# Hybrid decoder step on one core: convolution taps, sigmoids and projection filler moved within a head group

### What is the reference?

```python
proj = h @ W['w_in'][l]
qa, fa, ia, ga, qb, kb, vb, uc, gl = jnp.split(proj, _split_points(), axis=-1)
qa = jax.nn.silu(qa).reshape(Bn, T, A_HEADS, A_DK)
log_f = jax.nn.log_sigmoid(ff)
ka = -jnp.expm1(log_f)
...
b = jnp.cumsum(gc, axis=2)
decay = jnp.exp(jnp.where(tri[:, :, None], diff, -jnp.inf))
att = jnp.einsum('bhtd,bhsd,bhtsd->bhts', qc, kc, decay)
o = jnp.einsum('bhts,bhsv->bhtv', att, vc) + jnp.einsum('bhtd,bhdv->bhtv', qc * jnp.exp(b), S)
...
oa = _rmsnorm(oa.astype(dt), W['a_norm'][l]) * jax.nn.silu(ga.reshape(Bn, T, A_HEADS, A_DV))
...
u = ua * jax.nn.sigmoid(ug)
c = _causal_dwconv(u_full, W['conv_w'][l], W['conv_b'][l])
```

### What was edited?

- Taps: three run at attention's end, one each behind the second, third and fourth level, four after k's decay product; ten ran behind the first five levels before.
- The three sigmoids run on ScalarE at step 17 of the attention part, into the tiles of the group's keys, values and f; the q and gate products follow on VectorE before it waits for the attention's last results.
- The filler is counted in K steps: one each before and after the last value product, two after the turn of i, two between the last two level products and two behind them; the other places keep four.
- The tiles of ug and fT change places in memory, two semaphores are merged into others, and a wait within VectorE's chain now goes over the decay semaphore.

```diff
-LATE_TAPS = (2, 2, 2, 2, 2, 0, 0)
+MID_TAPS, LATE_TAPS, END_TAPS = 3, (0, 1, 1, 1, 0, 0, 0), 4
...
             def group(p, more):
-                def half(jj, h):
-
+                at = [0]
+
+                def fill(n):
+                    a = at[0]
+                    at[0] += n
+                    jj = A_UNITS + a // KD
+                    assert a // KD == (a + n - 1) // KD
                     if jj < units(more):
-                        unit_part(PRE + jj, p, range(4 * h, 4 * h + 4))
-
-                def half_b(s):
-                    half(A_UNITS + s // 2, s % 2)
+                        unit_part(PRE + jj, p, range(a % KD, a % KD + n))
...
+                    if s == 18:
+                        fill(1)
                     if s >= 4 and s % 2 == 0:
                         values(p, s // 2 - 2)
...
+                fill(1)
                 staged.wait(pe, p, 3)
                 at_ready.wait(pe, p, 16)
                 o_read.wait(pe, p, 8)
                 turn9(iT, 5).then_inc(ia_turned.sem, 1)
-                half_b(0)
+                fill(2)
                 qk_ready.wait(pe, p, 1)
                 va_staged.wait(pe, p, 1)
                 level_product(p, 0, kk, qA, 3, True)
-                half_b(1)
+                fill(4)
                 for j in range(NL):
...
-                    if j < 5:
-                        half_b(2 + j)
-                half_b(7)
+                    if j < 6:
+                        fill(4 if j < 5 else 2)
+                fill(2)
                 kd_ready.wait(pe, p, 1)
...
+                    if s == 17:
+                        staged.wait(act, p, A_UNITS - 1)
+                        kv_stored.wait(act, p, 32)
+                        z_ready.wait(act, p, NSET)
+                        act.activation(kT[:, :], qA[:, :], ACT.Sigmoid)
+                        act.activation(vT[:, :], gA[:, :], ACT.Sigmoid)
+                        b_ready.wait(act, p, 1)
+                        act.activation(fT[:, :], fT[:, :], ACT.Sigmoid, scale=-1.0).then_inc(sig_ready.sem, 1)
+                        lnexp()
...
-                act.activation(A(B_W[0], T), qA[:, :], ACT.Sigmoid)
-                act.activation(A(B_KK, T), fT[:, :], ACT.Sigmoid, scale=-1.0).then_inc(sig_ready.sem, 1)
-                act.activation(A(B_W[1], T), gA[:, :], ACT.Sigmoid).then_inc(g_sig.sem, 1)
-                lnexp()
...
+                sig_ready.wait(dve, p, 1)
+                dve.tensor_tensor(qA[:, :], qA[:, :], kT[:, :], ALU.mult)
+                dve.tensor_tensor(gA[:, :], gA[:, :], vT[:, :], ALU.mult).then_inc(qk_ready.sem, 1)
+                for _ in range(MID_TAPS):
+                    tap()
                 a_ready.wait(dve, p, 16)
...
-                sig_ready.wait(dve, p, 1)
-                dve.tensor_tensor(qA[:, :], qA[:, :], w0, ALU.mult).then_inc(qk_ready.sem, 1)
-                b_ready.wait(dve, p, 1)
...
                 diff(0)
-                g_sig.wait(dve, p, 1)
-                dve.tensor_tensor(gA[:, :], gA[:, :], w1, ALU.mult)
...
-                assert taps[0] == CW
                 merge(NL)
                 dk_exp.wait(dve, p, 1)
                 dve.tensor_tensor(A(B_KD, T), A(B_KD, T), kk, ALU.mult).then_inc(kd_ready.sem, 1)
+                for _ in range(END_TAPS):
+                    tap()
+                assert taps[0] == CW
```

More of the change, by code:

```diff
@@ L92 @@
 AT_AT = (A_AT, A_AT + 512) * 4 + (A_AT, A_KS) * 4
-B_T1, B_B, B_D, B_W, B_KK, B_ATT, B_QB, B_KD = 0, 1056, 2112, (3168, 4224), 5280, 6336, 7392, 8448
+B_T1, B_B, B_D, B_W, B_ATT, B_QB, B_KD = 0, 1056, 2112, (3168, 4224), 6336, 7392, 8448
 B_VA, B_KDT, B_S0, B_O, B_OSQ, B_RS = 9504, 10656, 11808, 12832, 13888, 14944
@@ L171, in build @@
         vT = sb("vT", [P, T], F32, s2)
-        fT = sb("fT", [P, T], F32, s2)
+        ug = sb("ug", [P, T], F32, s2)
         qA = sb("qA", [P, T], F32, s2)
@@ L176, in build @@
         ua = sb("ua", [P, T], F32, s2)
-        ug = sb("ug", [P, T], F32, s2)
+        fT = sb("fT", [P, T], F32, s2)
         ar = sb("arena", [P, ARENA], F32, s2)
@@ L303, in build @@
         t1_ready = S("f_log", 1)
-        sig_ready, g_sig = S("sigmoids", 1), S("gate_sigmoid", 1)
+        sig_ready = S("sigmoids", 1)
         ia_turned, va_staged = S("ia_turned", 1), S("va_staged", 1)
-        b_ready, eb_ready, qb_ready = S("decay_sum", 1), S("decay_exp", 1), S("q_decayed", 1)
+        b_ready, eb_ready, qb_ready = S("decay_then_its_sum", 2), S("decay_exp", 1), S("q_decayed", 1)
         qk_ready = S("q_gated", 1)
@@ L697, in group @@
                     kv_stored.wait(sp, NH - 1, 32)
-                    b_ready.wait(sp, NH - 1, 1)
-                    sig_ready.wait(sp, NH - 1, 1)
+                    b_ready.wait(sp, NH - 1, 2)
+                    qk_ready.wait(sp, NH - 1, 1)
                     sp.dma_start(bf[:, :, :], dr["ob_d"].rearrange("(k p) t -> p k t", p=P)).then_inc(of_in[0], 16)
@@ L1056, in _ @@
             wb = [A(o, T) for o in B_W]
-            kk, att, qbt, kd = A(B_KK, T), A(B_ATT, T), A(B_QB, T), A(B_KD, T)
+            kk, att, qbt, kd = fT[:, :], A(B_ATT, T), A(B_QB, T), A(B_KD, T)
             va = A(B_VA, 9 * P).rearrange("p (n d) -> p n d", n=9)
@@ L1141, in group @@
                 turn9(kd, 3).then_inc(kd_turned.sem, 1)
-                half_b(8)
+                fill(4)
                 kdt_staged.wait(pe, p, 1)
@@ L1152, in group @@
                 mm.then_inc(um_done.sem, 1)
-                half_b(9)
+                fill(4)
                 s_ready.wait(pe, p, 1)
@@ L1168, in group @@
                 if more:
-                    half_b(10)
+                    fill(4)
                 else:
@@ L1177, in group @@
                 if more:
-                    half_b(11)
+                    fill(4)
                 else:
@@ L1552, in group @@
                 act.activation(A(B_VA + 1024, P, slice(0, SM)), ps[0:SM, 7, 0:P], ACT.Copy).then_inc(va_staged.sem, 1)
-                b_ready.wait(act, p, 1)
+                b_ready.wait(act, p, 2)
                 act.activation(A(B_QB, T), ua[:, :], ACT.Exp).then_inc(eb_ready.sem, 1)
@@ L1999, in group @@
                         t1_ready.wait(dve, p, 1)
-                        ch.link(dve.scalar_tensor_tensor(ua[:, :], fT[:, :], 0.0, ug[:, :], ALU.min, ALU.subtract))
+                        dve.scalar_tensor_tensor(ua[:, :], fT[:, :], 0.0, ug[:, :], ALU.min, ALU.subtract)\
+                            .then_inc(b_ready.sem, 1)
                     if s == 16:
+                        b_ready.wait(dve, p, 1)
                         dve.tensor_tensor_scan(ua[:, :], keep[:, :], ua[:, :], 0.0, ALU.mult, ALU.add)\
@@ L2014, in group @@
                 os_done.wait(dve, p, 1)
-                Bt, Dt, w0, w1 = ua[:, :], A(B_D, T), A(B_W[0], T), A(B_W[1], T)
-                kk, att, qbt = A(B_KK, T), A(B_ATT, T), A(B_QB, T)
-                sig_ready.wait(dve, p, 1)
-                dve.tensor_tensor(qA[:, :], qA[:, :], w0, ALU.mult).then_inc(qk_ready.sem, 1)
-                b_ready.wait(dve, p, 1)
+                Bt, Dt = ua[:, :], A(B_D, T)
+                kk, att, qbt = fT[:, :], A(B_ATT, T), A(B_QB, T)
+                b_ready.wait(dve, p, 2)
                 def blocks(ap, size):
@@ L2508 @@
 BRANCH = (1, 0, 2)
-CHAIN_V = 99
+CHAIN_V = 98
 _PARAMS = ("g_pre_mix", "g_post_mix", "g_pre_ffn", "g_post_ffn")
```

### What did one profiled run look like?

The page is one execution under the profiler, slowest core; times in us unless marked ns, Lnnn a source line. Parts: engine busy times, 40 slices in busy tenths (PEclk is TensorE's granted clock), DMA queues, the critical chain, the costliest instruction groups (busy, mean ns, idle before and its releaser), DMA issues.

```text
span 2001.5 us, 34002 instructions
## 1 busy us (share of the span) xinstructions
PE 1907.0 (95%) x13428; PEld 1831.9 (92%) x13428; DVE 1464.8 (73%) x1650; ACT 835.1 (42%) x1266; POOL 689.8 (34%) x428
## 2 busy tenths in 40 slices
PE   7999999999999999999999999899999998999997
PEld 7998989989888898989999999798999998999996
DVE  5788765888378692887846752798877878678877
ACT  5347313463235622365134431564544443433332
POOL 3322212221222221222223334145545444545475
PEclk9999999999999999999999999999999999999999
DMA  5221214112141211412274434134444454444234
GB/s 175 68 95 33 67 56 131 43 43 65 57 132 43 74 44 48 131 35 73 87 231 129 130 96 155 64 109 160 136 156 140 141 186 148 162 156 140 87 98 173
DMA packets 215869, 215.03 MB, mean 107 GB/s; under 512 B 18850, under 2 KB 168994, under 8 KB 215714
## 3 DMA queue, kind: packets, MB, share of 16 engines
q1 hardware_dynamic: 215714, 212.86, 32.8%
HBM read 148.81 MB, written 64.01 MB: 106 GB/s over the span
## 4 chain that ended last, share of the span: by engine, by line
PE 71%; DVE 15%; ACT 4%; issue 4%; DMA 3%; POOL 1%; SPq 1%; DVEq 0%; POOLq 0%; ACTq 0%
PE psum L598 36%; PE psum L1294 23%; PE psum L1013 2%; DVE arena L1963 2%; PE psum L436 1%; DVE arena L2047 1%; PE psum L992 1%; PE psum L1003 1%; PE psum L1046 1%; PE psum L1070 1%; ACT gate_logits L1393 1%; DVE arena L2031 1%; DVE arena L2083 1%; DVE arena L2082 1%; DVE arena L2032 1%
## 5 line engine op out<-in xcount | busy, mean ns | idle before, releaser
L598 PE MATMUL psum<-h_hi,w_hi 128*128 128x352 f32 x1644 | 367.5, 332 | 23.3 <-DVE h_lo L1880 12.2
L598 PE MATMUL psum<-h_hi,w_lo 128*128 128x352 f32 x1548 | 335.0, 324 | 0.0
L598 PE MATMUL psum<-h_lo,w_hi 128*128 128x352 f32 x1548 | 334.6, 324 | 0.0
L410 POOL CAST w_hi<-w_raw 128x1024 fp32r<-128x1024 f32 x60 | 73.6, 1227 | 742.6 <-PE psum L598 736.7
L598 PEld LDWEIGHTS psum<-h_hi,w_hi 128*128 128x128 f32 x1644 | 275.7, 190 | 42.5 <-issue 24.1
L598 PEld LDWEIGHTS psum<-h_hi,w_lo 128*128 128x128 f32 x1548 | 266.5, 189 | 0.0
L598 PEld LDWEIGHTS psum<-h_lo,w_hi 128*128 128x128 f32 x1548 | 264.4, 189 | 0.0
L1963 DVE SCALAR_TENSOR_TENSOR arena<-arena,conv_w_now 128x1024 f32<-128x1024 f32 x120 | 164.9, 1374 | 2.6
L412 POOL TENSOR_TENSOR w_lo<-w_raw,w_hi 128x1024 fp32r<-128x1024 f32 x60 | 164.3, 2739 | 4.8
L1476 ACT ACTIVATE arena<-psum 128x128 f32<-128x128 f32 (+7 forms) x64 | 41.5, 649 | 137.9 <-PE psum L1003 137.9
L1996 DVE TENSOR_TENSOR_SCAN arena<-arena 128x128 f32<-128x128 f32 (+7 forms) x64 | 92.6, 1448 | 2.2
(11 more groups left out here) (431 smaller groups left out, 4911.4 us busy)
## 6 DMA issues: line engine op xcount, KB each, us to landing
w_raw<-in_w_in SPq DMA_DIRECT2D x60, 512.0 KB, 3.9
w_raw<-in_w_ff SPq DMA_DIRECT2D x80, 256.0 KB, 3.9
hid_d<-h_lo_plain SPq DMA_DIRECT2D x14, 1056.0 KB, 4.2
g_d<-gate_logits SPq DMA_DIRECT2D x24, 528.0 KB, 2.7
gates<-g_d SPq DMA_DIRECT2D x24, 528.0 KB, 3.6
x_again<-hid_d SPq DMA_DIRECT2D x46, 264.0 KB, 3.5
h_lo_plain<-hid_d SPq DMA_DIRECT2D x36, 264.0 KB, 2.9
h_hi_plain<-in_w_ff SPq DMA_DIRECT2D x36, 256.0 KB, 6.0
```

The lines of the kernel that those rows point to most:

```text
L410: pool.tensor_copy(wh[:, s, :, :], raw[:, s, :, :]).then_inc(w_hi_set, 1)
L598: mm = pe.matmul(ps[:, b0 + g, 0:GW], w[:, k, :], x[:, k, g * GW:(g + 1) * GW], start=(k == 0 and w is w_hi and x is xh), stop=(k == kt - ...
```

### What were the times without the change?

| what | value |
|---|---|
| median of 3 runs | 2000.66 us (1998.54 to 2003.85) |
| profiled execution, its own time | 2003.33 us |
| its span | 2001.5 us |
| TensorE matmul busy | 1907.0 us, 95% |
| VectorE busy | 1464.8 us, 73% |
| ScalarE busy | 835.1 us, 42% |
| GpSimd busy | 689.8 us, 34% |
| granted TensorE clock, mean | 0.99 of full speed |
| convolution taps (line 1963) | 120 recorded, 164.9 us, mean 1374 ns |
| units' products (line 598), hi*hi | 1644 matmuls, 367.5 us, mean 332 ns |

### Did it help?

The changed kernel takes 1983.36 us (median of four executions, 1974.29 to 1983.99) beside 2002.26 us for the kernel before (four executions, 1998.54 to 2004.15): 0.99 times as long, 95% interval 0.9885 to 0.9916. The span of the profiled execution falls from 2001.5 to 1981.9 us.

The account below looks back on a forecast made before the run. TensorE bounds the kernel, 95% of the span at full granted clock; 18 us of closed gaps less some 3 us of new waits give 15 us, so 1985 us, range 1978 to 1994.

Parts of the forecast that it names:

- 18 us of closed TensorE gaps: In the four head groups, waits of level products and last value product close: about four thirds of 13.8 us.
- 3 us of new waits: In the four head groups, some 3 us of waits the change adds, taken off the 18 us.
- The gross sum: Closed TensorE waits in four groups, near 18 us, before some 3 us of new waits come off.
- 13.8 us: First three groups: level products wait 4.8, 3.1 and 2.1 us for VectorE, last value product 3.8 for ScalarE's copy.
- The 0.3 us it feared at the turn of k's product: Ahead of the turn of k, two K steps instead of four may show 0.3 us of wait.
- The sigmoid block: On ScalarE, 5.8 us in a 5.19 us hole: next copy about 0.6 us later, covered by TensorE's weight products.
- The rival: Sigmoid block delays last attention copies by 5.8 us: TensorE loses 23 us against 15 won, near 2009; slower had chance 0.05.
- The forecast's 1.37 us per tap: On VectorE, length of each tap moved into the idle holes at attention's end and behind the last level.

### Why was the prediction right?

The forecast was 1985 us: 18 us of closed TensorE gaps less 3 us of new waits. The kernel took 1983.4 us, 18.9 below the kernel before. The main cause is that TensorE, busy 1907 us in both kernels, lost 18.5 us of waits in the stretch of the four head groups (48.1 us before, 29.6 after); over the whole span its waits add up to 84.1 us before and 64.8 after. The mechanism of the forecast, gaps of TensorE closed while its own work stays the same, held. Its two terms were both off the same way, by 2 and 1.5 us, so no error cancelled another.

- **The gross sum was a little short.** The forecast read 13.8 us off the first three groups and scaled it to four, about 18. Over the whole span the rows that vanished held 19.9 us: 18.3 of the kind it had counted (6.4, 5.0, 4.1 and 2.8) and 1.6 at the turn of i (its transposition by TensorE) behind attention, which it had left out.
- **The new waits were overrated.** It allowed 3 us. One row grew clearly in the groups, TensorE's wait for the copy of gate logits, from 3.3 to 4.8 us: the K step (nine matmuls of projection filler) ahead of the last value product waits 0.36 us per group. The 0.3 us it feared at the turn of k's product does not appear.
- **The sigmoid block was sized right.** Two table loads of 1.28 us and three passes of about 1.07 us were put into a hole of 5.19 us on ScalarE. The copy behind them started 1.64 us after TensorE began the turn that it empties, instead of 1.21, and TensorE shows no wait there, from 193.9 to 209.3 us. The rival, in which the whole 5.8 us fall on TensorE and the kernel ends near 2009 us, did not happen. The Trainium skill (ScalarE: Activation LUTs, What ACT_TABLE_LOAD costs) gives about 1283 ns for a table load; this trace agrees with 1.28 us.
- **What the prediction did not say is which part carries the gain.** It spoke first of the taps that leave VectorE's level loop, and of the filler for the last level product and the last value product, without a price for either. With the taps put back alone the kernel took 1987.4 us, 4.0 more (6.1 by the kernel before timed beside each), and 5.3 of the 6.9 us of waits on VectorE at the other levels returned. With the filler back in halves of four K steps alone it took 1995.3 us, 12.0 more (14.0): the gaps at the last value product (5.0 us), the turn of i (1.6) and the last level product (6.4) returned though taps and sigmoids stayed moved. The forecast had listed the last one too among the waits on a VectorE that carries taps, but no tap ran behind the last two levels; the half step of filler that it put there, two K steps, is what closed it. With only the two K steps ahead of the last level product taken out, its 6.4 us came back, 1.6 per group: the product before ended at 265.9 us, its merge ran from 266.0 to 267.4, and the last product began at 267.5. The merge can't begin before its product ends, so only work put between the two products fills that gap.
- **The parts need each other.** The filler's new order without the rest, on the kernel before, took 1996.4 us, 5.1 below and not 12. It takes two K steps from behind the turn of i, and there the first level product then waits for ScalarE's copy, 1.78 us per group and 7.1 in all, because the sigmoid block stands ahead of that copy. With the sigmoids put back alone in the changed kernel the same 7.1 us appeared, and the time was 1989.4. Taps and sigmoids moved without the filler won 4.9 us. The two halves alone give 5.1 + 4.9 = 10.0 us; together they give 18.9. In waits the halves close 4.7 and 7.3 of the 19.3 us, and the 7.3 that are missing are about those 7.1.
- **What stays open.** The changed kernel's eight executions had a mean granted clock of 0.9884 of full speed, the thirteen of the kernel before that were timed last 0.9897. An estimate from these: 0.0013 of 1983 us, 2.6 us given back. The profiled executions show one place where it goes: right behind the state products that end a group, the clock fell to about half for 3 to 4 us in three of four groups of the changed kernel, in all four of its second profiled execution, and in one of four of the kernel before. In the first group, where it fell, the four K steps there took 7.45 us; in the second, where it did not, 5.87. Why it falls there more often in the changed kernel is not shown: with the filler back in halves it fell in three groups too, with the taps or the sigmoids back in one.

### What carries over to other kernels?

When one engine is busy 95% of the span, list its waits, ask of each whether the engine it waits for was late or whether nothing else had been put in the place, and cut the filler into pieces small enough to stand in exactly those places; a chain of product, merge, product waits for the merge even if every engine is early. Look at what a piece of filler covered at its old place before moving it: here it covered a sigmoid block, and moving the filler while the block stayed opened a new wait of 7.1 us. Work of an engine that is not the bound goes into the idle stretch of its own timeline, measured there, not into the loop that feeds the bound engine.

### What did the runs show of the hardware?

The granted clock of TensorE fell without idle time of the engine ahead of it. In the changed kernel's first group it was 1.00 over 17.3 us in which TensorE was busy throughout, and then 0.54 over the next 3.5 us. The last 5.6 us before the fall (291.82 to 297.40) were the small products that end a group, the last sixteen with four columns each. The windows view (stretch, length, TensorE busy and matmuls, granted clock, share and rate of the DMA engines):

```profile
280.00:297.30 17.30, 17.30 (x119) 1.00 0.39 108
297.30:300.80 3.50, 3.50 (x15) 0.54 0.45 134
300.80:304.80 4.00, 4.00 (x26) 0.98 0.00 0
```

Full speed is the level of 2.4 GHz, and 0.54 is nearly all at 1.2 GHz. Three matmuls took 1.09 us there and 0.65 behind it. In the second group the same small products came ahead and the clock did not fall (last row):

```profile
295.60 1.95 PE L1170 MATMUL psum<-arena 128*128 128x4 f32 x16
297.40 1.09 PE L598 MATMUL psum<-h_hi,w_hi 128*128 128x352 f32 x3
...
301.45 0.65 PE L598 MATMUL psum<-h_hi,w_lo 128*128 128x352 f32 x3
...
533.90 0.73 PE L598 MATMUL psum<-h_hi,w_hi 128*128 128x352 f32 x3
```

The Trainium skill (TensorE: Matmul & The Clock Gate, Part 1) says that the throttled state is the default and that activity releases it. This trace agrees with the release, since the clock was 0.98 again over the 4 us from 300.80, under the K steps. Why the clock fell in a stretch without idle time, and in one group but not in the next, no run here shows.

VectorE and GpSimd lengthen each other's work. In the first three groups the four taps behind the last level took 7.89 to 7.91 us, and GpSimd's cast and subtraction lay inside them; in the fourth group no GpSimd work does, and they took 5.23. GpSimd took longer too: 1.50 and 3.24 us in the first group, against 1.04 for the cast at 257.36 us, while VectorE stood idle, and 2.40 for the subtraction behind it.

```profile
275.18 1.50 POOL L410 CAST w_hi<-w_raw 128x1024 fp32r<-128x1024 f32 x1 [14.30 <-PE psum L598]
276.76 3.24 POOL L412 TENSOR_TENSOR w_lo<-w_raw,w_hi 128x1024 fp32r<-128x1024 f32 x1
```

```profile
980.43 5.23 DVE L1973 SCALAR_TENSOR_TENSOR arena<-arena,conv_w_now 128x1024 f32<-128x1024 f32 x4
```

It is not every overlap that costs VectorE: a tap that began at 241.66 us, ahead of a cast at 242.14, took 1.27 us, as taps without GpSimd work do (1.26 to 1.29), and the cast took 1.68. The forecast's 1.37 us per tap was the mean over both cases. Behind the last level the hole had room for the longer taps.
